# Experts in an order made on the chip: ranked by count, the ranks spread over the places

### Which function is being tuned?

```python
def moe_ffn(h, w_router, b_router, w1, b1, w2, b2):
    logits = (xf @ w_router + b_router).astype(jnp.float32)     # 256 x 32
    top_vals, top_idx = lax.top_k(logits, TOP_K)                # 4 of 32
    gates = jax.nn.softmax(top_vals, axis=-1)
    ...
    def expert_block(args):
        xblk, e = args
        hcat = xblk @ w1[e] + b1[e]                             # 1024 -> 2048
        return clamped_swiglu(hcat) @ w2[e] + b2[e]             # 1024 -> 1024
    ...
    out = jnp.zeros((T, D), h.dtype).at[buf_tok].add(yb * buf_g[:, None].astype(yb.dtype))
```

### What was edited?

After the counts are known, VectorE makes each expert's rank: the number of experts whose key (32 times the count, less the expert's number) is larger, where experts 0 and 1 have keys above all others. A fixed table `RANK_AT` says which rank stands at which place; a matrix that has a 1 where an expert's rank is the rank of a place is multiplied on TensorE with the expert numbers, the counts, the slot positions and the gates, between the w1 units of expert 0. From place 2 on, the queue reads the expert's number from a table into a register and loads w1 and w2 at it; TensorE reads its counts from the permuted tables; `ptab` and `which_e` are overwritten in permuted order.

```diff
@@ -42,6 +42,9 @@
 LAT = Q_LORA + KV_LORA + ROPE
 NE, TOPK = 32, 4
+RANK_AT = (0, 1, 17, 9, 25, 5, 21, 13, 29, 3, 19, 11, 27, 7, 23, 15, 2, 18, 10, 26, 6, 22, 14, 30, 4, 20, 12, 28, 8, 24, 16, 31)
 EPS = 1e-6
@@ -553,12 +568,22 @@
                 sp.dma_start(moe_slot(s), w1_v[e, :, k, :]).then_inc(slot_landed(s), 16)
-            def load(e, b, j):
+            def expert_at(place):
+                if isinstance(place, int) and place < 2:
+                    return place
+                if isinstance(place, int) and place == 2:
+                    sp.wait_ge(placed, 1)
+                return sp.value_load(expert_i[0:1, place:place + 1] if isinstance(place, int) else expert_i[0:1, bass.ds(place, 1)],
+                                     min_val=0, max_val=NE - 1)
+            def load(e, b, j, expert):
                 s = slot_of(e, b, j)
                 if j < 8:
-                    w1_unit(e + 1, j, s)
+                    w1_unit(expert, j, s)
                 else:
-                    sp.dma_start(moe_slot(s), w2_v[e, j - 8]).then_inc(slot_landed(s), 16)
+                    sp.dma_start(moe_slot(s), w2_v[expert, j - 8]).then_inc(slot_landed(s), 16)
@@ -575,13 +600,15 @@
                 def step(e, b):
                     for j in step_units(e):
+                        if j in (0, 8):
+                            expert = expert_at(e if j else e + 1)
                         if not r and first_step(e) and j == 0:
                             sp.wait_ge(h2_made, 2)
                             sp.wait_ge(x_saved, 16)
                             sp.wait_ge(g_saved, 16)
                         if r or not (first_step(e) and j < MORE_SLOTS):
                             sp.wait_ge(unit_done, r * UNITS + unit_no(e, j) + 1 - MOE_SLOTS)
-                        load(e, b, j)
+                        load(e, b, j, expert)
@@ -696,6 +723,9 @@
                 pool.memset(which_h[rows, (part % 2) * HALF:(part % 2 + 1) * HALF], 1.0).then_inc(which_made, 1)
                 pool.wait_ge(which_made, part + 6)
+            for place, rank in enumerate(RANK_AT):
+                ins = pool.memset(ranks_at[:, place:place + 1], float(rank))
+            ins.then_inc(ranks_set, 1)
             pool.memset(zero[:], 0.0).then_inc(acc_clear, 1)
@@ -792,6 +822,8 @@
                 def step(e, b):
+                    if first_step(e) and not r:
+                        pool.wait_ge(placed, 1)
                     if not (isinstance(e, int) and e + 2 >= NE):
@@ -1258,6 +1290,7 @@
             ins.then_inc(sel_made, 1)
             b = take(dve, "dve", "cnt")
+            dve.tensor_copy(ranks[:, 3:4], b[0:NE, NE:NE + 1])
             dve.tensor_copy(rt[:, TMP], b[:, 0:NE]).then_inc(out_dve, 1)
@@ -1273,6 +1306,55 @@
                 dve.tensor_copy(gT[:, tt * P:(tt + 1) * P], b[0:NE, 0:P]).then_inc(out_dve, 1)
+            dve.tensor_scalar(keys[:, 0:NE], iota[:, 0:NE], -1.0, float(NE - 1), ALU.mult, ALU.add).then_inc(keyed, 1)
+            dve.wait_ge(keyed, 1)
+            dve.memset(keys[:, 0:1], float(131072 + NE - 1))
+            dve.memset(keys[:, 1:2], float(65536 + NE - 2)).then_inc(keyed, 1)
+            dve.wait_ge(keyed, 2)
+            dve.wait_ge(which_made, 4)
+            dve.tensor_tensor(keys[0:NE, NE:2 * NE], keys[0:NE, 0:NE], ident[0:NE, 0:NE], ALU.mult)
+            dve.tensor_tensor(keys[0:NE, 2 * NE:3 * NE], ident[0:NE, 0:NE], iota[0:NE, 0:NE], ALU.mult)
+            dve.tensor_tensor(keys[:, 3 * NE:4 * NE], which_e[:], iota[:, 0:NE], ALU.mult).then_inc(keyed, 1)
+            dve.wait_ge(keyed, 3)
+            dve.tensor_reduce(own[0:NE, 0:2], keys[0:NE, NE:3 * NE].rearrange("p (a e) -> p a e", a=2), AX, ALU.add)
+            dve.tensor_reduce(own[:, 2:3], keys[:, 3 * NE:4 * NE], AX, ALU.add).then_inc(keyed, 1)
+            dve.wait_ge(keyed, 4)
+            dve.wait_ge(ranks_set, 1)
+            dve.tensor_scalar(places[0:NE, 0:NE], rt[0:NE, TMP], float(NE), None, ALU.mult).then_inc(in_order, 1)
+            dve.tensor_scalar(ranks[:, 0:1], ranks[:, 3:4], float(NE), own[0:NE, 0:1], ALU.mult, ALU.add).then_inc(in_order, 1)
+            dve.wait_ge(in_order, 2)
+            dve.tensor_tensor(places[0:NE, 0:NE], places[0:NE, 0:NE], keys[0:NE, 0:NE], ALU.add).then_inc(in_order, 1)
+            dve.wait_ge(in_order, 3)
+            dve.tensor_scalar(places[0:NE, 0:NE], places[0:NE, 0:NE], ranks[:, 0:1], None, ALU.is_gt).then_inc(in_order, 1)
+            dve.wait_ge(in_order, 4)
+            dve.tensor_reduce(ranks[:, 1:2], places[0:NE, 0:NE], AX, ALU.add).then_inc(in_order, 1)
+            dve.wait_ge(in_order, 5)
+            dve.tensor_scalar(places[0:NE, 0:NE], ranks_at[:], ranks[:, 1:2], None, ALU.is_equal).then_inc(in_order, 1)
+            dve.wait_ge(in_order, 6)
+            dve.tensor_scalar(places[0:NE, NE:2 * NE], places[0:NE, 0:NE], own[0:NE, 1:2], None, ALU.mult)
+            dve.tensor_scalar(places[0:NE, 2 * NE:3 * NE], places[0:NE, 0:NE], ranks[:, 3:4], None, ALU.mult).then_inc(order_made, 1)
+            def put_in_place():
+                dve.wait_ge(places_turned, 1)
+                dve.tensor_copy(posT[:], ps[4][0:NE, 0:TT * P]).then_inc(places_out, 1)
+                dve.wait_ge(order_made, 2)
+                dve.tensor_copy(expert_i[:], ps[5][:, 0:NE])
+                dve.tensor_copy(cnt_at[:], ps[5][:, NE:2 * NE])
+                dve.tensor_copy(rt[:, TMP], ps[5][:, NE:2 * NE]).then_inc(in_order, 1)
+                dve.wait_ge(in_order, 7)
+                both = rt[:, TMP].rearrange("p (n x) -> p n x", x=2)
+                dve.tensor_tensor(rt[:, TMP + 1, 0:PAIRS].unsqueeze(2), both[:, :, 0:1], both[:, :, 1:2], ALU.max).then_inc(in_order, 1)
+                dve.wait_ge(in_order, 8)
+                dve.tensor_copy(pair_at[:].rearrange("p (n x) -> p n x", x=2), rt[:, TMP + 1, 0:PAIRS].unsqueeze(2).to_broadcast([P, PAIRS, 2]))
+                dve.wait_ge(scalars_made, 2)
+                dve.wait_ge(pick_made, 2)
+                dve.tensor_copy(pt[:], ps[5][:, P:2 * P].rearrange("p (c e) -> p e c", e=NE))
+                dve.tensor_scalar(which_e[:], ps[5][:, 0:NE], own[:, 2:3], None, ALU.is_equal).then_inc(placed, 1)
@@ -1296,6 +1378,8 @@
                 dve.wait_ge(acc_clear, 8)
+                if not r:
+                    put_in_place()
@@ -1579,7 +1663,9 @@
             b = open_bank(pe, "cnt")
             for tt in range(TT):
-                ins = pe.matmul(b[:, 0:NE], ones, rt[:, MASK + tt], start=(tt == 0), stop=(tt == 1))
+                pe.matmul(b[:, 0:NE], ones, rt[:, MASK + tt], start=(tt == 0), stop=(tt == 1))
+            for tt in range(TT):
+                ins = pe.matmul(b[0:NE, NE:NE + 1], rt[:, MASK + tt], ones[:, 0:1], start=(tt == 0), stop=(tt == 1), skip_group_check=True)
             ins.then_inc(full_f, 1)
@@ -1601,6 +1687,8 @@
                     if r:
                         return None
+                    if not isinstance(e, int) or e >= 2:
+                        table = cnt_at if table is cnt_i else pair_at
                     return pe.value_load(table[0:1, e:e + 1] if isinstance(e, int) else table[0:1, bass.ds(e, 1)], min_val=0, max_val=TT * P)
@@ -1727,6 +1815,19 @@
                     landed_first(pe, m, r)
                     w1_unit(m, m, 0, count)
+                    if m == 0 and not r:
+                        for tt in range(TT):
+                            ins = pe.transpose(ps[4][0:NE, tt * P:(tt + 1) * P], ptab[:, :, tt], ident)
+                        ins.then_inc(places_turned, 1)
+                    if m == 2 and not r:
+                        pe.wait_ge(places_out, 1)
+                        pe.wait_ge(order_made, 1)
+                        pe.matmul(ps[5][:, 0:2 * NE], ones[0:NE, :], places[:, NE:3 * NE], start=True, stop=True, skip_group_check=True)
+                        for i, table in enumerate((posT, gT)):
+                            for tt in range(TT):
+                                ins = pe.matmul(ps[5][:, P + (2 * i + tt) * NE:P + (2 * i + tt + 1) * NE], table[:, tt * P:(tt + 1) * P],
+                                                places[:, 0:NE], start=True, stop=True, skip_group_check=True)
+                        ins.then_inc(order_made, 1)
                 turn_hidden(0, count)
@@ -1754,6 +1855,8 @@
                     if b == 0 and not (isinstance(e, int) and e + 2 >= NE):
                         pe.wait_ge(wT_made, r * PAIRS + n + 1)
+                        if first_step(e) and not r:
+                            pe.wait_ge(placed, 1)
                         gather(n + 1, flag(pair_i, e + 2))
                         pe.wait_ge(gather_used, r * 2 * PAIRS + 2 * n + 3)
                     elif b == 0:
```

More of the change, by code:

```diff
@@ L231, in build @@
         ovf_i = tile("ovf_i", [P, 1], I32)
+        expert_i = tile("expert_i", [P, NE], I32)
+        cnt_at = tile("cnt_at", [P, NE], I32)
+        pair_at = tile("pair_at", [P, NE], I32)
         st = tile("st", [P, 96])
@@ L287, in build @@
```

(9 more changed lines are left out.)

### Where does the old version spend its time?

One profiled execution on the slowest core, in us unless ns is written; L12 is line 12 of the kernel. 1 busy time (PEld: TensorE's weight loads), 2 busy tenths in 40 slices (PEclk: granted clock), 3 DMA queues, 4 the chain that ended last, 5 costly groups with the idle time before them and its releaser, 6 DMA issues.

```text
span 1395.5 us, 17298 instructions
## 1 busy us (share of the span) xinstructions
PE 1255.6 (90%) x5972; PEld 613.3 (44%) x5973; DVE 525.2 (38%) x600; ACT 335.4 (24%) x478; POOL 212.9 (15%) x339
## 2 busy tenths in 40 slices
PE   4899877886779999999999999999888899999994
PEld 1685666665433434444353434434233243434331
DVE  3454777756233222322231423433224232213233
ACT  1243233433022212221221222222122122111222
POOL 2222332312211202101010112102011011101000
PEclk9899777897699999999999999999999999999996
DMA  9854555646499999999999999999999999998971
GB/s 366 234 190 162 181 197 183 216 148 252 180 375 421 421 403 374 416 422 413 372 377 333 398 379 422 422 421 422 422 422 421 422 423 421 422 356 320 353 319 74
DMA packets 76260, 470.13 MB, mean 337 GB/s; under 512 B 7968, under 2 KB 8112, under 8 KB 25536
## 3 DMA queue, kind: packets, MB, share of 16 engines
q1 hardware_dynamic: 73408, 460.10, 83.1%
q0 software_dynamic: 2816, 9.55, 2.1%
HBM read 466.99 MB, written 2.62 MB: 337 GB/s over the span
## 4 chain that ended last, share of the span: by engine, by line
PE 75%; DMA 11%; DVE 5%; SPq 3%; ACT 3%; issue 2%; POOL 0%; DVEq 0%; ACTq 0%; POOLq 0%
PE bank L1650 31%; PE bank L1664 16%; PE bank L1414 10%; DMA t_ring<-in_w 9%; PE bank L1624 6%; SPq L554 3%; PE bank L1709 3%; DMA t_ring<-in_w_ada 2%; PE bank L1679 1%; PE bank L1534 1%; PE bank L1637 1%; ACT t_ring_lo L427 1%; PE bank L1510 1%; PE bank L1692 1%; DVE t_nmx L1156 1%
## 5 line engine op out<-in xcount | busy, mean ns | idle before, releaser
L1650 PE MATMUL bank<-t_ring,a_tok 128*64 128x512 f32 x1216 | 275.1, 598 | 10.0 <-DMA t_ring<-in_w 10.0
L1664 PE MATMUL bank<-t_ring,a_uT 128*64 128x512 f32 x1152 | 257.8, 598 | 19.9 <-issue 10.2
L1650 PE MATMUL bank<-a_more_ring,a_tok 128*64 128x512 f32 x1152 | 259.1, 599 | 0.0
L1287 DVE SCALAR_TENSOR_TENSOR a_ys_lo<-bank,a_share,a_ys_hi 64x512 fp32r<-64x512 f32 x128 | 90.5, 747 | 229.8 <-ACT a_ys_hi L968 228.7
L984 ACT ACTIVATE a_lin<-bank 128x512 f32<-128x512 f32 x64 | 38.3, 598 | 531.1 <-PE bank L1650 525.7
L1650 PEld LDWEIGHTS bank<-t_ring,a_tok 128*64 128x64 f32 x1216 | 84.1, 137 | 184.6 <-issue 184.3
L1664 PEld LDWEIGHTS bank<-t_ring,a_uT 128*64 128x64 f32 x1152 | 82.0, 137 | 182.6 <-issue 182.2
L1315 DVE TENSOR_SCALAR a_glu<-bank 128x512 f32<-128x512 f32 x64 | 41.8, 689 | 314.2 <-PE bank L1650 314.2
L1650 PEld LDWEIGHTS bank<-a_more_ring,a_tok 128*64 128x64 f32 x1152 | 78.3, 137 | 151.9 <-issue 151.7
L968 ACT ACTIVATE a_ys_hi<-bank,a_share 64x512 fp32r<-64x512 f32 x128 | 80.5, 677 | 233.2 <-PE bank L1664 232.4
L774 POOL COPY a_pick<-a_which_e 128x1 f32 (+1 forms) x32 | 8.2, 256 | 641.0 <-PE bank L1650 640.9
(11 more groups left out here) (229 smaller groups left out, 1312.9 us busy)
## 6 DMA issues: line engine op xcount, KB each, us to landing
t_ring<-in_w SPq DMA_DIRECT2D x256, 1024.0 KB, 13.1
a_more_ring<-in_w SPq DMA_DIRECT2D x128, 1024.0 KB, 12.0
t_ring<-in_w_ada SPq DMA_DIRECT2D x24, 1024.0 KB, 5.2
t_ring<-in_w_in SPq DMA_DIRECT2D x14, 1024.0 KB, 5.3
t_ring<-in_w_out SPq DMA_DIRECT2D x4, 1024.0 KB, 5.0
a_gates<-in_b_gate POOLq DMA_DIRECT2D x2, 1024.0 KB, 8.2
t_ring<-in_w_na_up SPq DMA_DIRECT2D x2, 1024.0 KB, 4.9
t_ring<-in_w_mla_up SPq DMA_DIRECT2D x2, 1024.0 KB, 4.8
```

Source lines behind the costliest of these rows:

```text
L1287: dve.scalar_tensor_tensor(ys_lo[rows, g, part], ps[4 + g][rows, :], share[rows, g, part:part + 1], ys_hi[rows, g, part].bitcast(F32), ALU ...
L1650: ins = pe.matmul(ps[2 * g + c // 2][h * HALF:(h + 1) * HALF], tok[:, g, k, x], w[:, c * BANK:(c + 1) * BANK], start=False, stop=(k == KD ...
L1664: ins = pe.matmul(ps[4 + g][rows * HALF:(rows + 1) * HALF], uT[:, g, 2 * (blk // 2) + k, blk % 2], w[:, k, part * BANK:(part + 1) * BANK], ...
```

### What were the times without the change?

| what | value |
|---|---|
| median of three runs | 1396.85 us |
| profiled execution: its own time / span in the profile | 1397.35 / 1395.5 us |
| TensorE (PE) busy | 1255.6 us (90%) |
| VectorE (DVE) / ScalarE (ACT) / GpSimd (POOL) busy | 525.2 / 335.4 / 212.9 us |
| chain that ended last | PE 75%, DMA 11%, DVE 5%, SPq (the load queue) 3%, ACT 3% |
| mean granted TensorE clock | 0.944 of full speed |
| read from memory | 466.99 MB, mean 337 GB/s |

### What was expected?

The prediction took TensorE and the weight stream to bind in turn in the expert part. From 1396.85 us it took 13 us of starving and added 3 us of set-up, about 1386.5; it predicted 1386 us, 1374 to 1396.

### Faster or slower?

Faster: a run takes 1.6% less time than it did.

The changed kernel takes 1375.39 us (median of four runs, 1370.67 to 1377.05) against 1396.89 us for the kernel before (1395.45 to 1397.78). The ratio is 0.9842, with a 95% interval of 0.9816 to 0.9867: 1.6% faster, 21.5 us. The spans of the two profiled executions are 1395.5 and 1373.6 us.

A forecast was written before the change was run, and what follows sets the result against it.

The forecast's parts named there:

- the ring of 12 loads: Expert part: light experts empty it by about 4 us each, a heavy one fills it by about 23 us.
- the size of the starving: Expert part: TensorE waits 10.0 + 9.7 us for weights; of 19.7 us about 13 come back.
- the seven light experts at the end: Last run of light experts: TensorE probably starves for the last one or two, some 6 us.
- the price: Nine small TensorE products between the first units and waits around them: 2 to 3 us that later loads inherit.
- The rival that the queue's reads would cost 0.3 us each: Weight queue: some 60 expert-number reads add 18 us, outweighing 13 us, about 1404.5 us; chance of slower 0.09.

### Why the prediction missed the size of the gain

**The main cause of the measured outcome.** With the experts in the order of their numbers TensorE ran out of weights for 28.2 us between experts 18 and 26; with the five heavy experts (over 64 tokens, twice the products) spread over the places it waits for them for 0.4 us. Four runs show it. With all of the change's machinery but the order left at 0 to 31 the kernel took 1401.9 us, and ranked by count but with the five heavy experts put back at their old places 1401.8 us, against 1375.4 us for the change. And with a quarter of every load left out, so that weights can't run short, the kernel before fell from 1396.9 to 1365.3 us while the changed one stayed at 1375.4 us.

**The direction and the mechanism were right.** The prediction was 1386 us (1374 to 1396), faster with a chance of 0.82. It forecast a gain of some 11 us; the change brought 21.5 us, and the measured 1375.4 us lies at the edge of the range. Its argument: a light expert needs 25.5 us of TensorE and 29.8 us of loads, a heavy one some 53 us; so a heavy expert fills the ring of 12 loads and then stops the stream, and light ones drain the ring and then stop TensorE. Measured by the starts of the transposes, a light expert needs 25.85 us, and a heavy one 26.7 us more (14.2 + 7.6 us of products, 3.1 of gather, 1.8 of combine), 52.5 us. The five heavy ones landed at 16, 9, 24, 5 and 20, as read from the table of ranks.

**The step that failed: the size of the starving.** The prediction took what there was to win from TensorE's recorded waits for weights, 10.0 + 9.7 us, and expected 13 us of it back. The starving was 28.2 us. The two units of w1 at 1013.14 and 1015.62 us of the kernel before show why. Their starts are 2.48 us apart, the time of one load; without a shortage eight products take 8 x 0.2145 = 1.72 us (inside the unit the weight loads of two products start 0.43 us apart, at 1013.62 and 1014.05). So 0.76 us was lost, but the trace shows the first unit as busy for 1.94 us, and a wait of only 0.54. The 0.22 us between is a modelled end that overlaps real idleness. Over 35 waits that is 7.7 us, which takes 19.7 to 27.4. The Trainium skill says as much in "Perfetto Trace Analysis", section "Tensor Engine Instruction (MATMUL, LD_WEIGHTS)": the profiler estimates a matmul's end from the size of the instruction. This trace agrees, by the 0.22 us. The same sum fits the run with the heavy experts at places 2 to 6, which took 1430.0 us: 46.0 us in 91 waits and 20.0 us beside them make 66.0, where the distances between the transposes show some 66.5 us lost. The number could have been read without the waits: from 940 to 1175 us the stream was full and an expert went at the pace of its loads, 29.8 us, for some eight experts with 25.85 us of work each, which makes some 30 us.

**A second step: the seven light experts at the end.** The prediction set 6 us for TensorE starving at the last one or two of them. It was 0.4 us, one wait at 1337.8 us. The ring began to drain only when the last heavy expert's w2 was done and the stream was full again (357 GB/s in 1175 to 1200 us, 426 from 1200 on), and behind the last w1 there are only eight loads left. With the heavy experts put at places 2 to 6, the loads ahead lasted five light experts before the distances grew, and in the kernel before five to six behind the heavy one at 12; at the end about as many were asked of them. It held, with little to spare. So some 27.8 us came back and not 13: 1396.9 - 27.8 + 6.3 = 1375.4 us, where 6.3 us is only what is left for the price.

**The price was set too low.** The prediction gave 2 to 3 us for the set-up. With the machinery and the order left at 0 to 31 it measured 5.0 us, and with a quarter of every load left out of both kernels 10.1 us. What it foresaw is in the trace of the change, at the first expert's units (timeline):

```profile
374.84 0.41 PE L1820 MATMUL bank<-t_con,t_ptab 128*32 128x128 f32 x2
375.17 3.65 PE L1738 MATMUL bank<-t_ring,a_tok 128*64 128x512 f32 x16
...
378.76 0.43 PE L1825 MATMUL bank<-a_places,t_con 32*128 32x64 f32 x2
...
379.45 0.61 PE L1828 MATMUL bank<-a_places,a_gT 32*128 32x32 f32 x4
379.98 8.80 PE L1738 MATMUL bank<-t_ring,a_tok 128*64 128x512 f32 x40
...
381.02 0.24 DVE L1356 TENSOR_SCALAR a_which_e<-bank,a_own 128x32 f32<-128x32 f32 x1
```

The small products sit between the units, VectorE has its tables ready at 381.3 us, well before the activation asks for it at 388.8, and no wait for the queue's reads shows. From the router's product to the first transposes it is 49.17 us against 47.10: 2.1 us, as priced. What was not foreseen lies around it. TensorE restarts at half its clock, 1.2 GHz (granted clock 0.50), with the first transposes, after 6.6 us (6.7 after the change) of waiting for VectorE; it stays there longer after the change. The stretches of 5 us from 395 us, first the kernel before, then the changed one:

```profile
395.00:400.00 5.00, 5.00 (x22) 1.59 (x20) 0.00 (x0) 0.00 (x0) 0.80 (x2) 0.84 0.41 129
400.00:405.00 5.00, 5.00 (x26) 1.74 (x24) 0.10 (x1) 0.00 (x0) 0.00 (x1) 1.00 1.02 382
```

```profile
395.00:400.00 5.00, 4.54 (x12) 1.99 (x14) 0.04 (x1) 1.02 (x1) 0.00 (x0) 0.50 0.43 180
400.00:405.00 5.00, 5.00 (x22) 1.59 (x20) 0.00 (x0) 0.00 (x0) 0.80 (x2) 0.83 0.49 165
```

The clock then falls a second time after the change, where it did not before. The 32 products of the first expert's second layer, first the kernel before, then the changed one:

```profile
414.48 7.09 PE L1664 MATMUL bank<-t_ring,a_uT 128*64 128x512 f32 x32 [0.60 <-issue]
```

```profile
418.68 8.78 PE L1752 MATMUL bank<-t_ring,a_uT 128*64 128x512 f32 x32 [0.60 <-issue]
```

From the first to the second expert's transposes it is 29.5 us before and 31.9 us after: 0.7 us of the difference comes from the longer stay at half clock and 1.7 us from the second fall. The second fall is in three of the five traces with the machinery; with the order 0 to 31 it is missing, and the distance is 30.4 us. And the front half differs: the router's product starts at 342.6 and 344.9 us in the two traces without the machinery (short loads and full), at 345.9 to 347.6 us in the five traces with it, and most of that stands already at 298 us, ahead of nearly every instruction of the change. Why, no run here isolates.

Behind the 5.1 us between the two prices, 5.0 and 10.1 us, the traces show two differences, 0.7 and 3.4 us, without their causes. First, with the machinery TensorE starved less: from the transposes of expert 17 to those of expert 26 it takes 259.8 us in the kernel before, 259.1 us with the machinery and the order 0 to 31, and 257.1 us with the five heavy experts put back, against 231.7 us with short loads. That makes 28.2, 27.4 and 25.4 us of starving. With the machinery the stream ran at 425 in place of 422 GB/s there; whether that is why is not shown. Second, the kernel before lost 31.6 us with short loads and only 28.2 of them were starving; the other 3.4 us, before the first expert and behind the last, enter the 10.1 us and not the 5.0. So the price is known only as 5 to 10 us.

**The rival that the queue's reads would cost 0.3 us each**, about 1404.5 us, did not come about. No run shows the 0.3 us, and the stream among light experts is at 424 to 426 GB/s, not lower than before.

### What carries over to other kernels?

Where two resources alternate in binding and a ring of buffers stands between them, the sum of each one's work says little; what counts is how long a run of one kind the ring can bridge. Here 12 loads bridged about five light experts, and spreading five heavy ones so that no run was much longer won 26.5 us with the same work. To size such a gain, measure distances between starts of an instruction that comes once for each unit of work, and hold them against the same distance where nothing is short; waits in the trace are a lower bound. And since the order by count is worth that only while the stream is short, shortening the loads of the kernel before tells in one run, before the change is written, about how much can be won; the same cut in the changed kernel then shows what the machinery costs by itself.

### What did the runs show of the hardware?

- TensorE's recorded waits for loads stood for about 70% of the time lost: 19.7 of 28.2 us in the kernel before, 46.0 of about 66.5 us with the heavy experts at places 2 to 6 (24.8 + 21.2 us in 91 waits).
- One queue with loads of 1 MiB kept 424 to 426 GB/s wherever it ran without a gap in the four traces with the machinery and full loads (from 900 to 1225 us with the order 0 to 31), and 421 to 423 from 850 to 1225 us in the one profile of the kernel before. Whether indexing from a register or the execution makes the difference is open. The Trainium skill, "DMA: Bandwidth & Descriptors", section "Bandwidth", has 425 GB/s for one transfer of 16 MB on one core and 341 GB/s for one of 1 MB, both issued from GpSimd. The stream of 1 MiB loads here, issued from SyncE one behind the other, agrees with the first figure and not with the second.
- The granted clock fell to half for about 3 us at single places of the expert part ahead of the last expert's transposes, at 908 us before and at 418, 541 and 1227 us after, and each fall cost 1.6 to 1.7 us. The two levels are 1.2 and 2.4 GHz. Each of these falls began in a pause of TensorE of 0.60 to 0.88 us between an expert's gather and its second layer, after work without a gap. The kernel has 15 such pauses (10.2 us in all), so most of them brought no fall; what decides it no run here shows.
